# Expert units of 32 rows, four to a block, in a hybrid decoder step on one core

## The chip, the core and the metric

The kernel runs on one core of a Trainium2 chip. The metric is the time of one execution on the device, in microseconds (us), as the median of several runs. TensorE (PE) does the matrix products and VectorE (DVE), ScalarE (ACT), GpSimd (POOL) and SyncE (SP) the rest; each engine works through its own list of instructions and waits on semaphores. Here SP and POOL issue the transfers between HBM and the on-chip memory.

## The reference

One decoder layer over 2048 prompt tokens and 64 sample tokens, all in float32: projection, attention and a gated MLP, an output projection, then a mixture of experts and a final norm. Only the expert part matters for this change. Each of the 2112 tokens goes to two of 32 experts; each expert is a SwiGLU layer with two matrices of 1024x512 and one of 512x1024, 2 MB each.

```python
def hier_moe(h, w_rg, b_rg, w_re, b_re, w_eg, w_eu, w_ed):
    ...
    g_prob = jax.nn.softmax((t @ w_rg + b_rg).astype(jnp.float32), axis=-1)
    g_p, g_idx = lax.top_k(g_prob, 1)
    ...
    e_top, e_idx = lax.top_k(e_logits, TOP_K)
    gate = jax.nn.softmax(e_top, axis=-1) * g_p
    expert = g_idx * EXPERTS_PER_GROUP + e_idx
    y = routed_experts(t, expert, gate, w_eg, w_eu, w_ed)

def routed_experts(t, expert, gate, w_eg, w_eu, w_ed):
    ...
    def expert_block(args):
        xblk, e = args
        return (jax.nn.silu(xblk @ w_eg[e]) * (xblk @ w_eu[e])) @ w_ed[e]
    ...
    out = jnp.zeros((n_tok + 1, D_MODEL), t.dtype).at[row_tok].add(yb * row_w[:, None].astype(yb.dtype))
```

With the reference's inputs the 32 experts get 7 to 714 assignments each, 4224 in all: 714, 402, 374, 317, 282, 201, 168, 165, 164, 144, 133, 113, 104, 95, 88, 87, 78, 69, 64, 61, 59, 56, 55, 44, 42, 42, 27, 27, 21, 14, 7, 7.

## The kernel before

The program runs its stages one after the other: modulation and input projection, attention, output projection with the router logits (`project`), then `routing`, `experts` and `combine`. The stages before `routing` and the stage `combine` keep their work.

`routing` (L1748) turns the router logits into a list of work. The assignments of one expert are cut into **units** of 64 rows. The experts are ordered by their number of units, largest first, and their units are numbered in that order. Two units make a **block** of 128 rows, one **slot** for each: slot 0 takes the first half of the units in rising order, slot 1 the rest from the end. DVE works out in a long row of small dependent operations the units of each expert (L1926 to L1929, by comparing with all possible counts), where each expert's units start, the expert of every unit, a flag `fresh` for each slot and block that says whether its expert differs from the block before (L1957 to L1961), then for each assignment its block and row (L1964 to L1987), and from that one-hot matrices with which PE makes the table `row_token` of the token in each row (L1861). `routing` is a block of its own: no engine starts the next stage before all have ended this one.

`experts` (L2002) has a place for the weights of one expert per slot and kind: `wg`, `wu` and `wd`, 2 MB each, so six places. A place is not doubled: a new expert's gate weights can be loaded as soon as the last block's gate product is done. In each step b, PE does the gate and up products of block b (L2139), the transposes of the rows of block b+1 (`turn_x`, L2132), the down product of block b-1 (L2167) and the transposes of block b's hidden rows (L2155). The 64 rows of a slot are a narrow matmul of their own with their slot's weights, so a product of a block is 16 matmuls of 128x64 by 128x512. ACT moves products out of PSUM (x, SiLU, y), and DVE multiplies gate and up.

SP walks in order, for each b: `load_g(b)` when gate b-1 is done, `load_u(b)` when up b-1 is done, `load_d(b-1)` when down b-2 is done, then `store_y(b-2)` (L2079 to L2096). A load looks at the flag of each slot in turn: if fresh it issues the 2 MB transfer, else it only raises the semaphore. All of these run on one queue, q1. POOL fetches the rows of block b by an indirect DMA into `xg` (L2122), one buffer, on the queue q0; it waits until `turn_x(b-1)` has read the last rows. The results go from the buffer `y` to DRAM, from where `combine` gathers them.

Of the kernel before, what the change touches and what calls it, by code (L numbers as in the profile page):

```python
# [25 lines left out]
ds = bass.ds  # L26
# [25 lines left out]
UNIT = 64  # L52
NU = (2 * NTOK + NE * (UNIT - 1)) // UNIT
NB = 2 * -(-NU // 4)
# [6 lines left out]
W_IN_ORDER = (4, 3, 0, 1, 2)  # L61
SURE_BLOCKS = 2 * NTOK // P // 2 * 2
# [607 lines left out]
def constants():  # L670
# [22 lines left out]
    for b in range(DB):  # L693
# [17 lines left out]
        "c_uid": np.stack([np.r_[np.arange(NB), -1 - np.arange(NB)], np.r_[np.zeros(NB), np.ones(NB)]], 1).astype(f),  # L711
# [1040 lines left out]
def routing(nc, io, mem, r):  # L1752
# [8 lines left out]
    with ExitStack() as ctx:  # L1761
# [8 lines left out]
        MAXU = (NTOK + UNIT - 1) // UNIT  # L1770
# [4 lines left out]
        uid = sb("uid", [2 * NB, 2])  # L1775
# [17 lines left out]
        cmp_b = sb("rt_cmp_b", [P, NE, MAXU])  # L1793
# [3 lines left out]
        dest = [sb("rt_dest1", [P, T]), sb("rt_dest2", [P, T])]  # L1797
        unit = sb("rt_unit", [P, 2, T])
        late = sb("rt_late", [P, 2, T])
        blk = sb("rt_blk", [P, 2, T])  # L1800
        row = sb("rt_row", [P, 2, T])
        ge = sb("rt_ge", [P, 2, T, NU])
# [3 lines left out]
        half = sb("rt_half", [P, 1])  # L1806
        total = sb("rt_units", [P, 1])
        last_unit = sb("rt_last_unit", [P, 1])
        key = sb("rt_key", [P, NE])
        cmp_h = sb("rt_cmp_h", [P, NB])  # L1810
        turn = sb("rt_turn", [P, 2, T])
        be_of = sb("rt_be_of", [2 * NB, 1])
        be = sb("rt_be", [1, 2, NB])
        fresh = sb("rt_fresh", [1, 2, NB])
        cmp_e = sb("rt_cmp_e", [2 * NB, NE])
        cmp_l = sb("rt_cmp_l", [2 * NB, NE])
# [3 lines left out]
        params_in = sem("rt_params_in")  # L1820
        own = sem("rt_dve_own")
# [12 lines left out]
        with nc.Block() as block:  # L1834
# [4 lines left out]

            @block.scalar  # L1840
# [7 lines left out]
            def _(pe):  # L1848
# [8 lines left out]
                pe.transpose(ps_tok[0:1, 128:128 + 2 * NB], be_of[:], mem["ident"][0:2 * NB, 0:2 * NB]).then_inc(be_turned, 1)  # L1857
# [8 lines left out]
            def _(dve):  # L1866
# [70 lines left out]
                c.step(v.tensor_scalar(last_unit[:], total[:], -1.0, None, ALU.add))  # L1937
# [61 lines left out]
                c.link(v.tensor_copy(r["row_token"][:, 0:NB], ps_tok[:, 0:NB]))  # L1999

def experts(nc, io, dram, mem, r):  # L2002

# [6 lines left out]
    with ExitStack() as ctx:  # L2010
# [53 lines left out]
        with nc.Block() as block:  # L2064
            @block.sync
            def _(sp):
# [487 lines left out]
```

## Time and profile before

| | us |
|---|---|
| median of 3 runs | 3191.66 (3190.53 to 3197.08) |
| the profiled execution | 3193.67 |
| its span, first instruction to last | 3192.1 |
| in it: stages before routing | to 2019.4 |
| routing | 2019.4 to 2093.6 |
| experts | 2093.6 to 3078.2 |
| combine | 3078.2 to 3192.1 |

The span is what the profile divides up; 1.6 us of the profiled execution lie outside it. Times in the rows are us from the start of the span. In a row of an instruction the number after its start is how long it (or a merged run of xN of it) took, and the bracket is how long its engine sat idle before and what ended that. PEld is the loading of weights into PE, which runs beside PE's matmuls. SPq rows are transfers that SP issues.

### The profile page before, as it was taken

The page shows a single profiled execution, that of the slowest core. Times are in us where ns is not written, and L with a number is a line of the kernel's source. Part 1 is how long each engine was busy: PE and PEld are TensorE (multiplying, and loading weights), DVE is VectorE, ACT ScalarE, POOL GpSimd, SP SyncE. Part 2 cuts the span into 40 slices and gives each one's busy share as a digit, 9 for nine tenths or more (in the row PEclk, how much of TensorE's full clock was granted, in tenths as well). Part 3 has the DMA queues.
Part 4 walks back from the last instruction along what each step waited for, and adds up shares of the span by engine and source line. Part 5 has one row for each costly group of instructions (what it writes and reads, how often), then busy time and mean ns, then how long its engine had stood idle before and what let it go on. Part 6 is the DMA issues. An engine that isn't in the chain of part 4 may idle for free. (4 is left out here: it accounts for less than half of the span.)

```text
span 3192.1 us, 53908 instructions
## 1 busy us (share of the span) xinstructions
PE 2847.3 (89%) x17499; PEld 1452.0 (45%) x17499; DVE 1258.9 (39%) x2627; ACT 921.4 (29%) x2039; POOL 443.1 (14%) x780
## 2 busy tenths in 40 slices
PE   4999999996999999999996999269999999999930
PEld 1444444444666666666663555133333333333310
DVE  2333333325777777767763555610000000000019
ACT  0222222223666666666650111001110111111114
POOL 0000000001323332322320110000000000000015
PEclk8999999997999999999997999569999999999975
DMA  8322211106989888888865553069998676566659
GB/s 280 119 93 93 92 41 43 41 32 215 358 308 328 314 278 317 301 279 303 275 232 171 188 181 115 15 237 328 325 340 289 226 261 227 197 214 204 221 188 350
DMA packets 278951, 687.84 MB, mean 215 GB/s; under 512 B 29151, under 2 KB 30559, under 8 KB 278615
## 3 DMA queue, kind: packets, MB, share of 16 engines
q1 hardware_dynamic: 208558, 455.20, 42.0%
q0 software_dynamic: 64656, 219.07, 19.0%
q10 hardware_dynamic: 5528, 11.02, 1.0%
q8 instruction: 105, 1.72, 0.2%
q14 instruction: 104, 0.84, 0.1%
HBM read 604.28 MB, written 80.90 MB: 215 GB/s over the span
## 5 line engine op out<-in xcount | busy, mean ns | idle before, releaser
L472 PE MATMUL z<-w_in_sb,hT 128*128 128x512 f32 (+1 forms) x1360 | 600.2, 595 | 0.6 <-ACT hT L519 0.6
L472 PEld LDWEIGHTS z<-w_in_sb,hT 128*128 128x128 f32 (+1 forms) x1360 | 248.9, 187 | 303.4 <-issue 303.2
L1065 POOL DMA_DIRECT2D v_ring<-cache_v x512 | 277.1, 542 | 657.5 <-PE ps_o L1175 476.8
L2139 PE MATMUL e_gu<-wg,xT 128*64 128x512 f32 x1312 | 293.8, 601 | 14.4 <-DMA wg<-w_exp_gate 13.7
L2167 PE MATMUL e_y<-wd,ehT 128*64 128x512 f32 x1312 | 294.0, 601 | 13.3 <-DMA wd<-w_exp_down 13.3
L2139 PE MATMUL e_gu<-wu,xT 128*64 128x512 f32 x1312 | 293.3, 600 | 8.4 <-DMA wu<-w_exp_up 8.4
L1145 PE MATMUL ps_turned<-ident,k_ring 128*128 128x128 f32 x2048 | 278.3, 279 | 1.1 <-ACT kTs L1250 0.8
L1145 PEld LDWEIGHTS ps_turned<-ident,k_ring 128*128 128x128 f32 x2048 | 226.5, 142 | 73.7 <-issue 63.8
L2210 DVE TENSOR_TENSOR hh<-e_gu,sg 128x512 f32<-128x512 f32 x41 | 28.3, 691 | 583.2 <-PE e_gu L2139 583.2
L1250 ACT ACTIVATE kTs<-ps_turned 128x512 f32<-128x512 f32 x384 | 219.4, 599 | 117.4 <-PE ps_turned L1145 116.2
L1278 ACT ACTIVATE p_probs<-p_scores,neg_chunk_max 128x512 f32<-128x512 f32 (+3 forms) x320 | 196.5, 622 | 57.2 <-DVE neg_chunk_max L1405 56.0
L1404 DVE TENSOR_REDUCE chunk_max<-p_scores 128x2 f32<-128x1024 f32 (+3 forms) x160 | 170.3, 1065 | 45.2 <-PE p_scores L1187 41.8
L2139 PEld LDWEIGHTS e_gu<-wu,xT 128*64 128x64 f32 x1312 | 96.3, 139 | 198.9 <-issue 198.9
L2139 PEld LDWEIGHTS e_gu<-wg,xT 128*64 128x64 f32 x1312 | 92.2, 138 | 187.2 <-issue 186.3
L2167 PEld LDWEIGHTS e_y<-wd,ehT 128*64 128x64 f32 x1312 | 91.5, 138 | 186.7 <-issue 186.7
L1187 PE MATMUL p_scores<-kT,q_tile 64*128 64x512 f32 (+3 forms) x640 | 161.1, 581 | 12.7 <-ACT p_probs L1278 11.1
L2212 DVE COPY ehT<-e_h 128x512 f32<-128x512 f32 x41 | 28.3, 691 | 321.4 <-PE e_h L2155 321.4
L2184 ACT ACTIVATE xT<-e_x 128x1024 f32<-128x1024 f32 x42 | 43.0, 1023 | 378.8 <-PE e_x L2132 378.8
L1207 PEld LDWEIGHTS p_o<-V,aT 128*128 128x128 f32 x1088 | 127.3, 193 | 36.2 <-ACT aT L1293 16.5
L1207 PE MATMUL p_o<-V,aT 128*128 128x128 f32 x1088 | 138.1, 281 | 3.6 <-ACT aT L1293 1.6
L1156 PE MATMUL ps_s<-kTs,q_all 128*32 128x512 f32 x1024 | 135.8, 606 | 2.3 <-ACT kTs L1250 2.0
L2119 POOL CAST gather_idx<-row_token 128x1 int32 (+1 forms) x42 | 7.8, 185 | 935.7 <-PE e_x L2132 850.6
(330 smaller groups left out, 3194.1 us busy)
## 6 DMA issues: line engine op xcount, KB each, us to landing
v_ring<-cache_v POOLq DMA_DIRECT2D x512, 256.0 KB, 4.9
k_ring<-cache_k SPq DMA_DIRECT2D x512, 256.0 KB, 4.9
wg<-w_exp_gate SPq DMA_DIRECT2D x33, 2048.0 KB, 9.8
wu<-w_exp_up SPq DMA_DIRECT2D x33, 2048.0 KB, 11.5
wd<-w_exp_down SPq DMA_DIRECT2D x33, 2048.0 KB, 9.4
scratch_y<-y SPq DMA_DIRECT2D x41, 512.0 KB, 9.3
V<-w_ada SPq DMA_DIRECT2D x10, 2048.0 KB, 8.1
w_in_sb<-w_in SPq DMA_DIRECT2D x5, 2048.0 KB, 17.5
```

The source lines that it names most:

```text
L472: last = pe.matmul(z[0:R, c, :], hT[:, k, 0:R], w[:, k, c * 512:(c + 1) * 512], start=(k == 0), stop=(k == KD - 1))
L1065: eng.dma_start(ring[:, u, j, :], cache[0, ds(page, 1)].rearrange(layout)).then_inc(arrived[u], 16)
L1145: last = pe.transpose(turned("turn_k", n, h)[:, j * P:(j + 1) * P], k_ring[:, n % K_RING, j, h * P:(h + 1) * P], ident[:])
L1156: last = pe.matmul(ps_s[32 * h:32 * h + 32, :], q_cols(n // STEPS, h, second), kTs[:, n % 2, h, :], start=(second == 0), stop=(second == 1 ...
L1187: last = pe.matmul(ps_c[:, m, 0:width(g, c)], q[rows, i % 2, h, :], kT[rows, h, c * CW:c * CW + width(g, c)], start=True, stop=True)
L1207: last = pe.matmul(ps_v[:, 0:DV], aT[:, (n + c) % A_RING, j, :], V[:, 4 * c + j, h * DV:(h + 1) * DV], start=(c == 0 and j == 0), stop=(c ...
L1250: nc.scalar.activation(kTs[:, n % 2, h, :], turned("turn_k", n, h), ACT.Copy)\
L1278: nc.scalar.activation(p_slot(g, c, m), ps_c[:, m, 0:width(g, c)], ACT.Exp, bias=nm[:, g % 2, m, c:c + 1], scale=SCALE, accum_out=ls[:, g ...
L1404: chain.link(v.tensor_reduce(p_mx[:, :, c], ps_c[:, :, 0:wd], AX.X, ALU.max))
L2139: last = pe.matmul(ps_gu[rows, n, :], xT[:, k, rows], w[:, s, k, :], start=(k == 0), stop=(k == KD - 1), skip_group_check=True)
L2167: last = pe.matmul(ps_y[rows, half, :], hT[:, k, rows], wd[:, s, k, half * 512:(half + 1) * 512], start=(k == 0), stop=(k == KF - 1), skip ...
L2184: nc.scalar.activation(xT[:], ps_x[:], ACT.Copy).then_inc(xT_kept, 1)
```

## The change

Units are 32 rows and four make a block (`PARTS` = 4), with four slots and so twelve places of 2 MB for weights. The slots take the four quarters of the ordered units, all in rising order: unit u is in slot u // blocks. The routing works out the same tables by rounding (adding and taking away 1.5 x 2^23) in place of comparisons with all possible counts, and does the two assignments of a token together. As soon as the experts of the units are known, SP loads the gate and up weights of block 0 from within `routing`; the first step of `experts` loads only the down weights.

Since the places for weights take the memory, other buffers are shared: the result `y` is the buffer `xg` into which the rows are gathered, the hidden rows are multiplied in place, and `hh`, `hT` and tables lie in a buffer `keep` that earlier stages use for other things. The gather of block b therefore also waits for the store of the result of block b-3.

```diff
-UNIT = 64
+UNIT = 32
+PARTS = P // UNIT
 NU = (2 * NTOK + NE * (UNIT - 1)) // UNIT
-NB = 2 * -(-NU // 4)
+NB = 2 * -(-NU // (2 * PARTS))
...
+def load_expert(sp, dst, src, e, arrived):
+    sp.dma_start(dst, src[0, ds(e, 1)].rearrange("o (k p) n -> p (o k) n", p=P)).then_inc(arrived, 16)
...
+                sp.wait_ge(experts_known, 1)
+                first = [sp.value_load(r["unit_expert"][0:1, s * (NB + 2):s * (NB + 2) + 1], min_val=0, max_val=NE - 1)
+                         for s in range(PARTS)]
+                for name, src in (("wg", "w_exp_gate"), ("wu", "w_exp_up")):
+                    for s in range(PARTS):
+                        load_expert(sp, w[name][:, s], io[src], first[s], w[name + "_in"][s])
...
-                c.link(v.tensor_scalar(nb[:], off[:, T, :], 1.0 / UNIT, None, ALU.mult))
-                c.link(v.tensor_tensor(cmp_b[:], nb[:].unsqueeze(2).to_broadcast([P, NE, MAXU]),
-                                       iota[:, 0:MAXU].unsqueeze(1).to_broadcast([P, NE, MAXU]), ALU.is_gt))
-                c.link(v.tensor_reduce(nb[:], cmp_b[:], AX.X, ALU.add))
+                def whole(x):
+
+                    c.link(v.tensor_scalar(x, x, WHOLE, None, ALU.add))
+                    c.link(v.tensor_scalar(x, x, -WHOLE, None, ALU.add))
+
+                c.link(v.tensor_scalar(nb[:], off[:, T, :], 1.0 / UNIT, (UNIT - 1) / (2.0 * UNIT), ALU.mult, ALU.add))
+                whole(nb[:])
...
+                c.link(v.tensor_copy(r["unit_expert"][:].rearrange("p (s b) -> p s b", s=PARTS)[:, :, 0:NB], be[:]))
+                dve.sem_inc(experts_known, 1)
...
-                    c.link(v.tensor_scalar(unit[:, k, :], dest[k][:], 1.0 / UNIT, None, ALU.mult))
-                    c.link(v.tensor_tensor(ge[:, k], unit[:, k, :].unsqueeze(2).to_broadcast([P, T, NU]),
-                                           iota[:, 0:NU].unsqueeze(1).to_broadcast([P, T, NU]), ALU.is_ge))
-                    c.link(v.tensor_reduce(unit[:, k, :], ge[:, k], AX.X, ALU.add))
-                    c.link(v.tensor_scalar(unit[:, k, :], unit[:, k, :], -1.0, None, ALU.add))
...
+                c.link(v.tensor_scalar(unit[:], dest[:], 1.0 / UNIT, -(UNIT - 1) / (2.0 * UNIT), ALU.mult, ALU.add))
+                whole(unit[:])
...
-        wg = sb("wg", [P, 2, KD, DE])
-        wu = sb("wu", [P, 2, KD, DE])
-        wd = sb("wd", [P, 2, KF, D])
+        wg, wu, wg_in, wu_in = w["wg"], w["wu"], w["wg_in"], w["wu_in"]
+        wd = sb("wd", [P, PARTS, KF, D])
+        wd_in = [sem(f"wd_in{s}") for s in range(PARTS)]
...
-        sg = sb("sg", [P, DE])
-        hh = sb("hh", [P, DE])
-        hT = sb("ehT", [P, KF, P])
-        y = sb("y", [P, D])
+        hh = mem["keep"][:, 0:DE]
+        hT = mem["keep"][:, DE:2 * DE].rearrange("p (k t) -> p k t", k=KF)
+        y = xg
...
-                    for s in range(2):
+                    for s in range(PARTS):
                         at = ds(b + s * (NB + 2), 1)
                         fresh = sp.value_load(r["fresh"][0:1, at], min_val=0, max_val=1)
                         with sp.If(fresh == 1):
...
                 def step(b):
-                    load_g(b)
-                    load_u(b)
                     if not isinstance(b, int) or b >= 1:
+                        load_g(b)
+                        load_u(b)
+                    if isinstance(b, int) and b == 0:
+                        load_d(0)
+                    if not isinstance(b, int) or b >= 2:
                         load_d(b - 1)
                     if not isinstance(b, int) or b >= 2:
                         store_y(b - 2)
...
                 def gather(b):
                     waited(pool, xT_done, b)
+                    waited(pool, y_out, 16 * (b - 2))
                     pool.sem_inc(held_pool, 1)
...
                     for k in range(KD):
-                        for s in range(2):
+                        for s in range(PARTS):
                             rows = slice(UNIT * s, UNIT * (s + 1))
                             last = pe.matmul(ps_gu[rows, n, :], xT[:, k, rows], w[:, s, k, :],
...
-                    nc.scalar.activation(sg[:], ps_gu[:, 0, :], ACT.Silu).then_inc(sg_ready, 1)
+                    nc.scalar.activation(hh[:], ps_gu[:, 0, :], ACT.Silu).then_inc(sg_ready, 1)
```

In the rows of the order below, the name in a waits bracket is that of the earlier stage's semaphore whose number is used again.

**PE, one step of `experts`** (gate, up, rows of the next block, down of the last, hidden rows), before:

```order
L2139 MATMUL e_gu<-wg,xT 64x512 x16
L2139 MATMUL e_gu<-wu,xT 64x512 x16
L2132 MATMUL e_x<-ident,xg 128x128 x8
L2167 MATMUL e_y<-wd,ehT 64x512 x16
L2155 MATMUL e_h<-ident,hh 128x128 x4
```

and of the changed kernel:

```order
L2177 MATMUL e_gu<-wg,xT 32x512 x32
L2177 MATMUL e_gu<-wu,xT 32x512 x32
L2170 MATMUL e_x<-ident,xg 128x128 x8
L2205 MATMUL e_y<-wd,kept_between 32x512 x32
L2193 MATMUL e_h<-ident,kept_between 128x128 x4
```

The order of the step stands as it was; each product has twice as many matmuls of half the rows.

**POOL, the gathers of the first four blocks**, before (`qk_copied` is the number of `xT_done`, `ob_std` that of `idx_ready`):

```order
L2055 TENSOR_LOAD blocks_in_use
L2055 ISA x2
L2119 CAST gather_idx<-row_token 128x1
L2122 DMA xg<-scratch_h,gather_idx 128x1024 [waits ob_std]
L2119 CAST gather_idx<-row_token 128x1 [waits qk_copied]
```

and of the changed kernel, from the third gather on (`obT_ready` is the number of `xT_done`, `late_zeroed` that of `y_out`):

```order
L2157 CAST gather_idx<-kept_between 128x1 [waits obT_ready]
L2160 DMA xg<-scratch_h,gather_idx 128x1024 [waits qT_ready]
L2157 CAST gather_idx<-kept_between 128x1 [waits obT_ready,late_zeroed]
L2092 UNCONDITIONAL_BRANCH
L2093 COMPARE_AND_BRANCH
L71 ISA [waits obT_ready]
L2157 ISA [waits late_zeroed]
```

From block 3 on every gather stands behind two semaphores, the transposes of the last rows and the store of a result.

**SP, the end of `routing` and the start of `experts`**, before:

```order
L1838 DMA uid<-c_uid 100x2
L1834 UNCONDITIONAL_BRANCH
L2065 UNCONDITIONAL_BRANCH [waits barrier_Pool_Activation_PE_DVE_SP_release]
L2055 TENSOR_LOAD blocks_in_use
L2055 ISA x2
L2071 TENSOR_LOAD unit_fresh
```

and of the changed kernel (`z_done1` is the number of `experts_known`; three more loads of `unit_expert` and of `wg` like the ones shown are left out):

```order
L1861 DMA uid<-c_uid 84x4
L1864 TENSOR_LOAD unit_expert [waits z_done1]
...
L1772 DMA wg<-w_exp_gate 128x8x512
...
L1772 DMA wu<-w_exp_up 128x8x512 x4
L1857 UNCONDITIONAL_BRANCH
L2099 UNCONDITIONAL_BRANCH [waits barrier_Pool_Activation_PE_DVE_SP_release]
L2089 TENSOR_LOAD blocks_in_use
```

Eight transfers of 2 MB moved from behind the barrier that ends `routing` to ahead of it.

## Rows read from the trace of the kernel before

**Rows 1.** Busy time by stretch; last three columns: PE clock, DMA share, GB/s

```profile
2163.30:2500.00 336.70, 329.32 (x1555) 117.15 (x1556) 20.04 (x29) 38.20 (x44) 15.84 (x28) 0.98 0.90 316
2500.00:2750.00 250.00, 250.00 (x1202) 88.73 (x1200) 15.21 (x22) 29.08 (x33) 12.46 (x22) 1.00 0.68 231
```

**Rows 2.** Timeline, one step of `experts` without a wait: start, us, instruction

```profile
2482.69 1.09 PE L2132 MATMUL e_x<-ident,xg 128*128 128x128 f32 x8
...
2483.72 7.09 PE L2167 MATMUL e_y<-wd,ehT 128*64 128x512 f32 x32
...
2491.32 7.09 PE L2139 MATMUL e_gu<-wg,xT 128*64 128x512 f32 x32
...
2492.95 0.38 SPq L2096 DMA_DIRECT2D scratch_y<-y  x1
2498.24 7.04 PE L2139 MATMUL e_gu<-wu,xT 128*64 128x512 f32 x32
...
2505.20 1.09 PE L2132 MATMUL e_x<-ident,xg 128*128 128x128 f32 x8
```

**Rows 3.** Timeline, all four waits of PE for weights after 2163 us

```profile
2391.85 8.79 PE L2139 MATMUL e_gu<-wg,xT 128*64 128x512 f32 x32 [3.33 <-DMA wg<-w_exp_gate]
...
2402.68 8.78 PE L2139 MATMUL e_gu<-wu,xT 128*64 128x512 f32 x32 [2.05 <-DMA wu<-w_exp_up]
...
2437.00 8.78 PE L2167 MATMUL e_y<-wd,ehT 128*64 128x512 f32 x32 [2.00 <-DMA wd<-w_exp_down]
...
3065.50 8.75 PE L2167 MATMUL e_y<-wd,ehT 128*64 128x512 f32 x32 [11.33 <-DMA wd<-w_exp_down]
```

**Rows 4.** Timeline of attention, PE and PEld: matmuls of 32 columns

```profile
1004.05 1.92 PE L1156 MATMUL ps_s<-kTs,q_all 128*32 128x512 f32 x16
...
1004.05 0.16 PEld L1156 LDWEIGHTS ps_s<-kTs,q_all 128*32 128x32 f32 x8 [0.17 <-issue]
1004.51 0.13 PEld L1156 LDWEIGHTS ps_s<-kTs,q_all 128*32 128x32 f32 x4 [0.30 <-issue]
```

**Rows 5.** Tiles, in turn: wd 2448.3, store 2449.2, store 2875.7, gather 2462.5, gather 2485.0

```profile
DMA to landing us min/median/max: 8.8/8.8/8.8
...
DMA to landing us min/median/max: 9.2/9.2/9.2
...
DMA to landing us min/median/max: 2.6/2.6/2.6
...
DMA to landing us min/median/max: 4.3/4.3/4.3
...
DMA to landing us min/median/max: 8.2/8.2/8.2
```

**Rows 6.** Tile `unit_fresh`: SP's look at two stale slots, first and last start

```profile
L2071 SPq TENSOR_LOAD <-unit_fresh x2: 268/269/270, 2491.0 to 2491.9; - x2
```

**Rows 7.** Tiles wg and wu, first four loads: landing; ns to issue, first and last

```profile
DMA to landing us min/median/max: 10.1/12.4/14.7
...
L2074 SPq DMA_DIRECT2D wu<-w_exp_up x2: 2548/3758/4968, 2100.7 to 2104.9; - x2
...
DMA to landing us min/median/max: 18.0/18.9/19.7
```

**Rows 8.** Timeline, routing and the first blocks of `experts`

```profile
2056.89 0.18 DVE L1960 CAST unit_expert<-rt_be 1x50 int32<-1x50 f32 x1
...
2060.97 1.88 DVE L1971 TENSOR_TENSOR rt_ge<-rt_unit,iota 128x1649 f32<-128x1649 f32 x1
...
2078.62 14.75 PE L1861 MATMUL rt_ps_tok<-rt_oh_blk,rt_oh_row 128*128 128x50 f32 x68 [22.34 <-DVE rt_oh_blk L1996]
...
2093.42 0.20 DVE L1999 COPY row_token<-rt_ps_tok 128x50 f32<-128x50 f32 x1 [10.48 <-issue]
...
2113.47 6.89 PE L2139 MATMUL e_gu<-wg,xT 128*64 128x512 f32 x24 [10.41 <-DMA wg<-w_exp_gate]
...
2163.34 7.09 PE L2139 MATMUL e_gu<-wg,xT 128*64 128x512 f32 x32
```

More of the change, by code:

```diff
@@ L1749, in _, with expert_weights, sb, sem @@
                 logits(T - 1)
-def routing(nc, io, mem, r):
+def expert_weights(nc, ctx):
+    def sb(name, shape):
+        return ctx.enter_context(nc.sbuf_tensor(name, shape, F32))
+    def sem(name):
+        return ctx.enter_context(nc.semaphore(name))
+    return {
+        "wg": sb("wg", [P, PARTS, KD, DE]),
+        "wu": sb("wu", [P, PARTS, KD, DE]),
+        "wg_in": [sem(f"wg_in{s}") for s in range(PARTS)],
+        "wu_in": [sem(f"wu_in{s}") for s in range(PARTS)],
+    }
+def load_expert(sp, dst, src, e, arrived):
+    sp.dma_start(dst, src[0, ds(e, 1)].rearrange("o (k p) n -> p (o k) n", p=P)).then_inc(arrived, 16)
+def routing(nc, io, mem, r, w):
     with ExitStack() as ctx:
@@ new lines, in _ @@
+                c.link(v.tensor_reduce(part[:].rearrange("p k t -> p (k t)"), past[:], AX.X, ALU.add))
+                c.step(v.scalar_tensor_tensor(out=row[:], in0=part[:], scalar=float(UNIT), in1=row[:],
+                                              op0=ALU.mult, op1=ALU.add))
+                c.link(v.scalar_tensor_tensor(out=blk[:], in0=part[:], scalar=less[:, 0:1], in1=unit[:],
+                                              op0=ALU.mult, op1=ALU.add))
+                c.link(v.scalar_tensor_tensor(out=dest[:], in0=blk[:], scalar=float(P), in1=row[:], op0=ALU.mult, op1=ALU.add))
@@ L1989, in indicator @@
+                c.step(v.tensor_copy(r["dest"][:], dest[:]))
                 def indicator(x, n, k):
@@ L2159, in down @@
                     pe.wait_ge(hT_kept, b + 1)
-                    for s in range(2):
+                    for s in range(PARTS):
                         pe.wait_ge(wd_in[s], 16 * (b + 1))
@@ L2164, in down @@
                         for k in range(KF):
-                            for s in range(2):
+                            for s in range(PARTS):
                                 rows = slice(UNIT * s, UNIT * (s + 1))
@@ L2509, in program @@
         routed = {
-            "gate": sb("gate_weights", [P, 2, NT + 1]),
+            "gate": keep[:, 2 * DE:2 * DE + 2 * (NT + 1)].rearrange("p (k t) -> p k t", k=2),
             "dest": sb("dest_rows", [P, 2, NT + 1], I32),
-            "unit_expert": sb("unit_expert", [1, 2 * (NB + 2)], I32),
-            "fresh": sb("unit_fresh", [1, 2 * (NB + 2)], I32),
-            "row_token": sb("row_token", [P, NB + 2]),
+            "unit_expert": sb("unit_expert", [1, PARTS * (NB + 2)], I32),
+            "fresh": sb("unit_fresh", [1, PARTS * (NB + 2)], I32),
+            "row_token": keep[:, 2 * DE + 2 * (NT + 1):2 * DE + 2 * (NT + 1) + NB + 2],
             "blocks": sb("blocks_in_use", [1, 1], I32),
         }
-        routing(nc, io, mem, routed)
-        experts(nc, io, dram, mem, routed)
+        with ExitStack() as moe:
+            weights = expert_weights(nc, moe)
+            routing(nc, io, mem, routed, weights)
+            experts(nc, io, dram, mem, routed, weights)
         combine(nc, io, out, dram, mem, routed)
```

113 lines of the change are left out of this document (56 added, 57 removed).

## Prediction

> **What bounds the kernel now.** I read the busy times by stretch first: in the experts' stage PE is busy all the time at the full clock, 250.00 of 250.00 us, while DMA is 0.68 to 0.90 busy [rows 1]. The timeline of one step says what a block costs: from one set of row transposes to the next 2505.20 - 2482.69 = 22.51 us, with no gap for another engine [rows 2]. Waits for weights are few: after the first blocks there are four, 3.33 + 2.05 + 2.00 for the one block whose two slots change together, and 11.33 for the last down product; and each waited product ran 8.8 us and not 7.09, which is 1.7 more, the clock's price of a wait [rows 3]. So PE bounds the stage, block by block, and the transfers just fit beside it. Two things decide the change: how many blocks there are, and whether what it takes from the buffers still fits into 22.5 us.
>
> **Fewer blocks.** The tokens per expert give 82 units of 64, so 41 blocks, and 147 units of 32, so 37 blocks. 
> **The start.** The units' experts are known at 2057 [rows 8], a little earlier with the shorter arithmetic; SP's first load then goes out at about 2058. Loads in a row land 10.1 us after the first issue and then 5.4 to 6.6 us apart, and the queue takes only some two of them: SP was held 2.5 us at the third and 5.0 at the fourth, until 13 us after the first [rows 7]. So the eighth is issued at about 2058 + 13 + 4 x 5.6 = 2093, and SP, not DVE and PE, is the last at the barrier, where `routing` ended at 2093.6 before. What DVE saves (two comparisons of 1.88 us and two reductions like them [rows 8], some 11 us in all) is lost there; I cost it at nothing. But block 0's gate weights have landed by 2085 and the up weights by 2107. The gate product starts after gather and transposes at some 2104 and not at 2113.47, and nothing waits in the first two blocks: with one product at 8.8 us, as after the waits of [rows 3], the third gate starts at about 2144 and not 2163.34 [rows 8]. **-19** (bounds 0, if SP is held longer, and -30, if it is not held).
>
> **The shared buffer.** `y` is now `xg`, so the gather of block b+2 waits for the store of block b-1, and this is a new chain inside a step. I count from the end of the down product of b-1. PE goes on with 0.5 us of hidden rows, the gate and the up product, and wants the rows of b+2 at 2505.20 - 2490.81 = **14.4 us** [rows 2]. Meanwhile:
> - SP first does `load_d(b)`. A look at a stale slot takes 0.9 us [rows 6]; a load in slot 1 was issued 2.5 us after the down product's end (2448.3 after 2445.8) [rows 3, 5], so 1.6 for the fresh slot. A load in slot 3 goes out at 3 x 0.9 + 1.6 = 4.3.
> - It lands 8.8 later [rows 5], at 13.1. The store stands behind it on the same queue: issued 0.9 later it lands in 9.2, which is 1.3 behind the load; a store with nothing ahead lands in 2.6 [rows 5]. So 14.4.
> - POOL issues the gather 1.2 us after it is released (2485.0, transposes done at 2483.78) [rows 2, 5], at 15.6. It lands in 4.3 alone and in 8.2 beside a load [rows 5]: at 19.9 or 23.8.
>
> PE waits **5.5 us** where no gate load of block b+2 runs beside the gather, and **9.4** where one does (it is issued about 12 us into this span, so it does). Where no slot is fresh, the store is issued at 4.0, lands in 2.6 and the gather is in by 12.1 to 16.0: nothing, or under 2. Where two slots change, the second load adds 5.4 and its earlier slot takes off 0.9: about 10 and 13.9.
>
> How often follows from sorting the units into four quarters: 3, 4, 8 and 20 experts per slot, 35 loads of each kind (33 now). After block 0, 16 blocks have one fresh slot (the last of these, 35, counted with the end), six have two and block 36 has three. Of the other 15 singles, 12 have a fresh slot two blocks on and 3 do not; of the doubles four and two. 12 x 9.4 + 3 x 5.5 + 4 x 13.9 + 2 x 10 = **+205**. Each of these 21 waits costs the clock 1.7 [rows 3]: **+36**. Bounds: with every gather at 4.3 it is 62 less; with every gather 2 us later and the clock's price twice as long, 68 more.
>
> **The weights.** Waits of four slots raise no new cost by themselves: PE waits for the latest, and the pauses above let the queue run empty. Of block 11, the first double, I keep 5 us. The last block is dear: three down loads after the last-but-one down product, 1.6 + 8.8 + 2 x 5.6 = 21.6 less 0.5, plus 1.7, and six gate and up loads in a row before it, with about 14 us of waits: **+36**. Against that the four waits of before go, 18.7 + 4 x 1.7 = **-25.5**. Silu in place, the larger `fresh` tables and the buffers in `keep` cost nothing: ACT and DVE are idle most of a step. `combine` and the stages ahead are not touched.
>
> **The sum:** -90 - 19 + 205 + 36 + 5 + 36 - 25.5 = +147.5 on the profiled 3193.67; the median of the runs is 2 us lower, so **3339**.
>
> The trace also lets a rule be weighed. A 512 KB store took 2.6 us alone and 9.2 behind a load, a 2 MB load 8.8 [rows 5]. The Trainium skill, page "DMA: Bandwidth & Descriptors", section "Anatomy of one DMA", prices a transfer at about 2 us plus its bytes at 436 GB/s: by that, as an estimate, 3.2 us for 512 KB and 6.8 for 2 MB. The chain would then end at about 16.7, a wait would be 2.3 us and a double one 6.2, and the sum by that page would be near +15, a time near 3208, the low end of the second rival below. The trace disagrees for transfers that share the engines.
>
> **Rivals.**
> - *The chain fits.* If store and gather land within 14.4 us, PE never waits for rows. Then 205 + 36 go, but the double loads step in as the one of before did, 3.33 + 2.05 + 2.00 + 3 x 1.7 = 12.5 each [rows 3], six times 12.5, and 44 at the end: 3193.7 - 90 - 19 - 25.5 + 75 + 44 = **3178**, not slower. For it: a store and a gather with nothing beside them make it (12.1). Against it: 23 of 36 blocks have a load ahead of the store, which alone takes 13.1.
> - *Waits that feed on each other less.* A wait gives the queue time, so that the next block's loads are done earlier and the gather runs alone: all waits at 5.5 or less, down to 2. **3205 to 3280**. Against it: `load_g` is released by the gate product, which stands after the wait, so the loads move with it.
> - *Narrow matmuls that do not run side by side.* Loading one tile of weights would then lie on PE's path. The rows of attention show four in 0.43 us [rows 4], but over 16 records in a row, not 64. If four took 0.56 us in place of 0.43, each of 111 products would be 2 us longer, less the slack this gives to the rows: some **3480**. The Trainium skill, page "TensorE: Matmul & The Clock Gate", section "Part 3: Packing small matmuls", says that weight loads overlap running matmuls only if their row groups differ, which four column tiles over all 128 rows do not, and that four tiles gain 3.07-fold; by that the change would be much slower still. The trace speaks against that rule: eight loads hid in 0.16 us.
>
> **How the numbers follow.** Forecast, 3280 to 3398: 0.75. Smaller waits: 0.12. The chain fits: 0.07. Narrow matmuls or a longer chain, above 3398: 0.06. The range takes the forecast's whole span (down by 62 with every gather alone, up by some 60) and the nearer part of the smaller waits: 3262 to 3398. Only where the chain fits can it be faster. A measurement of this kernel can tell about 0.2% from no change; faster by over that 0.05, within it 0.03, slower 0.92.
>
> **What would show it.** Right: 37 blocks; gate, up and down products still 7.1 us where nothing was waited for; PE's idle time before the transposes of `xg`, put down to the DMA of `xg`, some 200 us in about 21 waits, each two steps after a fresh block; POOL's idle time ended by the store; the barrier of `routing` at about 2093 with SP last; a third gate near 2144. Wrong: idle time of PE before gate, up and down products in place of that (the chain fits), products of 9 us (narrow matmuls), or gathers that land in 4 us throughout.

## The result, and the profile after

The changed kernel takes **3330.3 us** (median of 4 runs, 3325.51 to 3336.89) against 3192.06 us of the kernel before on the same chip (4 runs, 3190.53 to 3197.08): a ratio of 1.0429, 95% interval 1.041 to 1.0448. It is 138 us slower; the forecast was 3339, inside a range of 3262 to 3398. The profiled run of after took 3336.89 us, its span is 3335.2 us (before 3192.1), so the two traces differ by 143.1 us.

The busy times by stretch, of after, answer to [rows 1]: from the third block's gate product to the last one's, and from there to the end of `experts`. The columns are the same.

```profile
2147.60:3155.00 1007.40, 814.81 (x6935) 266.75 (x6935) 47.02 (x68) 89.45 (x102) 38.49 (x68) 0.90 0.60 213
3155.00:3222.80 67.80, 34.75 (x272) 10.28 (x271) 2.08 (x3) 4.69 (x5) 1.13 (x2) 0.79 0.60 228
```

PE, which was busy through whole stretches before, now idles for 1007.40 - 814.81 = 193 us of the first row, and its clock is granted at 0.90 and not at 0.98 to 1.00. No other engine fills that time: ACT is busy for 89 us, POOL for 38, and the DMA engines for 0.60. An engine that idles while nothing else is full is waiting for a chain. The waits of PE and POOL in `experts` (total us, times, longest) name it:

```profile
PE e_x L2170 <- DMA xg<-scratch_h,gather_idx: 207.4, 24, 17.6
PE e_y L2205 <- DMA wd<-w_exp_down: 19.5, 1, 19.5
PE e_gu L2177 <- DMA wu<-w_exp_up: 8.7, 2, 6.8
PE e_gu L2177 <- DMA wg<-w_exp_gate: 3.5, 1, 3.5
...
POOL gather_idx L2157 <- DMA scratch_y<-xg: 984.3, 35, 38.1
```

PE waits for the rows of `xg`, and POOL, which issues their gather, waits for the store out of the same buffer. One step with the smallest common wait, from the timeline of after (PE, SP's queue and POOL; it answers to [rows 2]):

```profile
2237.50 7.07 PE L2205 MATMUL e_y<-wd,kept_between 128*32 128x512 f32 x64
...
2248.96 0.38 SPq L1772 DMA_DIRECT2D wd<-w_exp_down  x1
...
2249.88 0.37 SPq L2130 DMA_DIRECT2D scratch_y<-xg  x1
...
2251.98 7.05 PE L2177 MATMUL e_gu<-wu,xT 128*32 128x512 f32 x64
...
2260.18 0.95 POOL L2160 DMA_INDIRECT xg<-scratch_h,gather_idx  x1 [0.79 <-POOL gather_idx L2157]
...
2264.41 1.97 PE L2170 MATMUL e_x<-ident,xg 128*128 128x128 f32 x8 [5.38 <-DMA xg<-scratch_h,gather_idx]
2266.31 8.26 PE L2205 MATMUL e_y<-wd,kept_between 128*32 128x512 f32 x64
```

Read downwards: the down product ends at 2244.6. SP looks at the slots, and issues the one fresh load at 2248.96, 4.4 us later. The store follows at 2249.88. Its tile's landing time and, below it, the gather's:

```profile
DMA to landing us min/median/max: 9.1/9.1/9.1
...
DMA to landing us min/median/max: 4.2/4.2/4.2
```

So the store lands at 2258.97, the gather is issued 1.2 us later and lands at 2264.36, and PE, done with the up product at 2259.0, has idled for 5.38. A second price stands in the last two rows of the step: the transposes after the wait take 1.97 us and not 1.09, the down product 8.26 and not 7.07. PE's granted clock is 1.00 (2.4 GHz) while it works ahead of the wait, and 0.50 (1.2 GHz) from 2264.4 to 2268.3, after the wait. Where nothing was waited for, the three products take 7.05 to 7.07 us, as before: four narrow matmuls cost what two wider ones did.

### The profile page after: what moved, and what is told of

The parts are those of the page before. It is cut to its first block and busy times, and to the rows that moved or that the text cites. A ratio compares the mean times of both kernels' runs of the same rounds, so it can differ in the third digit from the quotient of the medians.

```text
span 3335.2 us, 61037 instructions
## 1 busy us (share of the span) xinstructions
PE 2798.6 (84%) x20620; PEld 1407.9 (42%) x20620; DVE 1242.9 (37%) x2603; ACT 911.7 (27%) x2027; POOL 435.7 (13%) x768
## 5 line engine op out<-in xcount | busy, mean ns | idle before, releaser
L2205 PE MATMUL e_y<-wd,kept_between 128*32 128x512 f32 x2368 | 292.8, 651 | 19.5 <-DMA wd<-w_exp_down 19.5
L2177 PE MATMUL e_gu<-wg,xT 128*32 128x512 f32 x2368 | 266.0, 602 | 5.3 <-DMA wg<-w_exp_gate 3.5
L2177 PE MATMUL e_gu<-wu,xT 128*32 128x512 f32 x2368 | 262.8, 596 | 8.7 <-DMA wu<-w_exp_up 8.7
L2170 PE MATMUL e_x<-ident,xg 128*128 128x128 f32 x304 | 61.0, 366 | 207.4 <-DMA xg<-scratch_h,gather_idx 207.4
L2248 DVE TENSOR_TENSOR kept_between<-e_gu,kept_between 128x512 f32<-128x512 f32 x37 | 25.6, 691 | 529.8 <-PE e_gu L2177 529.8
L2250 DVE COPY kept_between<-e_h 128x512 f32<-128x512 f32 x37 | 25.6, 692 | 523.4 <-PE e_h L2193 523.4
L1189 PE MATMUL p_scores<-kT,q_tile 64*128 64x512 f32 (+3 forms) x640 | 161.8, 583 | 12.7 <-ACT p_probs L1280 11.1
L2205 PEld LDWEIGHTS e_y<-wd,kept_between 128*32 128x32 f32 x2368 | 75.7, 119 | 212.8 <-issue 212.8
L2177 PEld LDWEIGHTS e_gu<-wu,xT 128*32 128x32 f32 x2368 | 77.5, 111 | 187.6 <-issue 187.6
L2170 PEld LDWEIGHTS e_x<-ident,xg 128*128 128x128 f32 x304 | 48.3, 189 | 240.1 <-DMA xg<-scratch_h,gather_idx 228.4
L2177 PEld LDWEIGHTS e_gu<-wg,xT 128*32 128x32 f32 x2368 | 74.4, 111 | 170.0 <-issue 167.5
## 6 DMA issues: line engine op xcount, KB each, us to landing
wu<-w_exp_up SPq DMA_DIRECT2D x35, 2048.0 KB, 15.4
```

The costliest lines, as they stand in the source:

```text
L1189: last = pe.matmul(ps_c[:, m, 0:width(g, c)], q[rows, i % 2, h, :], kT[rows, h, c * CW:c * CW + width(g, c)], start=True, stop=True)
L2170: last = pe.transpose(ps_x[:, k, :], xg[:, k * P:(k + 1) * P], ident[:])
L2177: last = pe.matmul(ps_gu[rows, n, :], xT[:, k, rows], w[:, s, k, :], start=(k == 0), stop=(k == KD - 1), skip_group_check=True)
L2205: last = pe.matmul(ps_y[rows, half, :], hT[:, k, rows], wd[:, s, k, half * 512:(half + 1) * 512], start=(k == 0), stop=(k == KF - 1), skip ...
```

## The experiments

**Theory A**: the time goes to the chain through the shared buffer, and what makes it too long is the store's place behind a 2 MB load. **Theory B**: four slots ask for more transfers at a time than the DMA engines carry, whatever the order. **Theory C**: the narrow matmuls, or the clock by itself. Each experiment is a change to the changed kernel, except e3, which is one to the kernel before.

### e1: the store on another queue

```diff
-                def store_y(b):
-                    sp.wait_ge(y_kept, b + 1)
-                    sp.sem_inc(held_sp, 1)
-                    sp.dma_start(dram["y"][ds(b * P, P), :], y[:]).then_inc(y_out, 16)
...
                     nc.scalar.activation(y[:].rearrange("p (a n) -> p a n", a=2), ps_y[:], ACT.Copy).then_inc(y_kept, 1)
+                    act.wait_ge(y_kept, b + 1)
+                    act.sem_inc(held_act, 1)
+                    act.dma_start(dram["y"][ds(b * P, P), :], y[:]).then_inc(y_out, 16)
```

SP's calls of `store_y` go too.

> The changed kernel, but the store of y is issued by ScalarE right after it has written y, on a queue of its own, and no longer by SyncE behind the down loads. Theory A (the shared buffer's chain costs the time: the store lands behind a 2 MB load on SyncE's queue, and the gather and so the transposes wait for it): the store no longer waits for the load ahead of it. It is issued about 1 us after the down product, takes between 2.6 us (alone, before) and some 6 beside a load, the gather another 1.2 to issue and 4.3 to 8.2 to land: 9 to 16.4 us after the down product, where PE wants the rows after 14.4. So the 22 waits for rows with 187 us fall to at most a few of 1 or 2 us, below 40 us in all, and with the clock's 2.2 us for each the time falls from 3330 by 130 to 160: 3170 to 3200, near or a little below the kernel before (3192). Theory B (the transfers of four slots as such no longer fit into a block: the DMA engines are short): the loads are the same, so the waits only move from the transposes to the gate, up and down products; the time stays within 3290 to 3335. Theory C (narrow matmuls or the lower clock by themselves): nothing changes, 3320 to 3335.

Measured: 3191.81 us (3184.52 to 3200.4, 10 runs), ratio to before 0.9995, interval 0.9982 to 1.0008. Theory A's figure. The same bytes move and the same products run, and 138 us are gone. PE's waits in `experts`, and the landing times of the stores of y (35 of them); below, of the 34 stores of after's steady blocks:

```profile
PE e_gu L2168 <- DMA wu<-w_exp_up: 41.0, 9, 8.6
PE e_y L2196 <- DMA wd<-w_exp_down: 38.3, 7, 20.6
PE e_gu L2168 <- DMA wg<-w_exp_gate: 21.7, 7, 8.6
PE e_x L2161 <- DMA xg<-scratch_h,gather_idx: 20.4, 4, 17.2
...
DMA to landing us min/median/max: 2.6/4.2/6.7
...
DMA to landing us min/median/max: 2.7/8.9/12.2
```

Of the 20.4 us for rows, 17.2 are the first gather, before there is anything to do; 3.2 are left of 187. A store on ScalarE's queue takes 2.6 us alone and at most 6.7 beside a load; of after's stores on SyncE's queue, the 22 that PE waited for stood behind loads and took 7.3 to 12.2. Both medians, 4.2 and 8.9, are over stores with and without a load. The Trainium skill, page "DMA: Bandwidth & Descriptors", section "Queues, rings and completion order", gives the reason: SyncE and ScalarE each have a row of rings on the same 16 DMA engines; within a ring the descriptors are consumed in order, and between rows an engine goes round robin, packet by packet. The trace agrees: beside a load the store shares (up to 6.7), behind it it queues (9.1 in the step above, where the load issued 0.9 us earlier took 8.8).

Theory B is not dead, though: the waits for weights rose from 19.5 + 8.7 + 3.5 = 31.7 us in 4 to 101.0 us in 23. That is what stands behind the chain.

### e2: the store ahead of the load, on the same queue

```diff
                     if not isinstance(b, int) or b >= 2:
-                        load_d(b - 1)
-                    if not isinstance(b, int) or b >= 2:
                         store_y(b - 2)
+                    if not isinstance(b, int) or b >= 2:
+                        load_d(b - 1)
```

> The changed kernel, but SyncE issues the store of a block ahead of the down loads of the next and not behind them; the queue stays the same. Theory A: the store is issued when y is written, about 1 us after the down product, with only loads of gate and up ahead of it that have mostly landed, so it lands in about 3 us, the gather is in by 9 to 13.5 us after the down product, ahead of the 14.4. The down loads go out about 1 to 2 us later than now; a load in slot 3 then lands by about 15 of the 22.5 us, and the up loads behind it later by as much. A second fresh slot makes gate or down products wait more than before. 3190 to 3235, above the run with ScalarE's store by 0 to 40. Theory B (transfers as such): 3290 to 3335. Theory C (narrow matmuls, clock): 3320 to 3335.

Measured: 3188.01 us (3186.53 to 3191.69, 10 runs), ratio 0.9985, interval 0.9976 to 0.9995. Two lines of the step change places, and 142 us are back. The expectation's lower end was 2 us too high, and its order was wrong: e2 was to be 0 to 40 us above e1 and is 4 below, with ranges that overlap. A step in its timeline, then the landing times of its store and its gather:

```profile
2254.41 0.38 SPq L2130 DMA_DIRECT2D scratch_y<-xg  x1
...
2258.32 0.95 POOL L2160 DMA_INDIRECT xg<-scratch_h,gather_idx  x1 [0.79 <-POOL gather_idx L2157]
2258.51 0.38 SPq L1772 DMA_DIRECT2D wd<-w_exp_down  x1
2260.41 7.05 PE L2177 MATMUL e_gu<-wu,xT 128*32 128x512 f32 x64
...
2267.39 1.09 PE L2170 MATMUL e_x<-ident,xg 128*128 128x128 f32 x8
...
DMA to landing us min/median/max: 2.7/2.7/2.7
...
DMA to landing us min/median/max: 8.5/8.5/8.5
```

The store is issued before the looks at the slots, lands 2.7 us later, and the gather, though it takes 8.5 us beside the down load, lands at 2266.79, before PE wants its rows. Transposes and products are back at 1.09 and 7.05 us. So neither another queue nor another buffer is needed: once the buffer is shared, the loss hangs on the place of the store. The edit does not clear every store: 7 of the 35 still stand behind gate and up loads of a block with two or three fresh slots and take 11.9 to 15.4 us, and 6.2 us of waits for rows are left in 5 besides the first gather's.

### e3: the kernel before, with only the sharing

```diff
-        y = sb("y", [P, D])
+        y = xg
...
                     waited(pool, xT_done, b)
+                    waited(pool, y_out, 16 * (b - 2))
```

> The kernel before (two slots of 64 rows), with only the shared buffer of the change: y is xg, and the gather of a block waits for the store of three blocks earlier. Theory A: a load of down weights stands ahead of the store in some 29 of its 41 blocks; with two slots the looks take 0.9 to 1.8 us less than with four, so a wait is 5 to 9 us less 1 to 2, with 2.2 each for the clock: 150 to 230 us on 3192, so 3340 to 3420, the waits put down to the DMA of xg at the transposes as in the changed kernel. Theory B (four slots) or C (narrow matmuls): the change's loss is not in the sharing, so 3190 to 3220.

Measured: 3412.87 us (3412.5 to 3417.13, 4 runs), ratio 1.0688, interval 1.067 to 1.0706: 221 us slower with 64 rows to a unit, two slots and no new routing. PE's waits for rows in it:

```profile
PE e_x L2133 <- DMA xg<-scratch_h,gather_idx: 181.3, 30, 11.3
```

One of the 30 is the first gather's, 7.5 us, which the kernel before has too; the other 29, as many as theory A counted, are 173.8 us, 6.0 each. Four slots and narrow matmuls are not needed for the loss. The sharing costs 221 us here and the store's place 142 in the changed kernel (e2) for about the same waits, 174 and 187 us: in the changed kernel waits for weights come up once those for rows are gone. In e2 they are 45.3 + 24.1 + 21.9 = 91.3 us against 31.7 in after; two slots had, after the first blocks, only the 18.7 of [rows 3].

### e4: y in a place of its own

```diff
-        y = xg
+        at_y = 2 * DE + 2 * (NT + 1) + NB + 2
+        y = mem["keep"][:, at_y:at_y + D // 4]
...
-                    sp.dma_start(dram["y"][ds(b * P, P), :], y[:]).then_inc(y_out, 16)
+                    sp.dma_start(dram["y"][ds(b * P, P), :].rearrange("p (a n) -> p a n", a=4),
+                                 y.unsqueeze(1).to_broadcast([P, 4, D // 4])).then_inc(y_out, 16)
...
-                    waited(pool, y_out, 16 * (b - 2))
...
-                    nc.scalar.activation(y[:].rearrange("p (a n) -> p a n", a=2), ps_y[:], ACT.Copy).then_inc(y_kept, 1)
+                    nc.scalar.activation(y, ps_y[:, 0, 0:D // 4], ACT.Copy).then_inc(y_kept, 1)
```

> The changed kernel, but y has a buffer of its own, of a quarter of its columns (no more fits), and the gather no longer waits for the store; the store writes that quarter four times, so it moves as many bytes as before, and three quarters of the result's columns are copies of the first. Everything else, the order on SyncE's queue too, stays. ScalarE's copy of y is shorter, which PE does not wait for. Theory A: PE's waits for rows go (187 us and 2.2 us of clock for each of 22), what is left are waits for weights of the blocks with two or three fresh slots: 3165 to 3200. Theory B (DMA engines short of four slots' loads): the same bytes move, so most of the waits come back at the gate, up and down products: 3270 to 3330. Theory C (narrow matmuls, clock): 3320 to 3335.

Measured: 3176.07 us (3170.44 to 3177.59, 4 runs), ratio 0.9948, interval 0.9931 to 0.9965; ScalarE's copy leaves out three quarters of y's columns. The order on SyncE's queue is that of the changed kernel, the store still lands behind the load, and nobody waits for that. PE's waits:

```profile
PE e_gu L2178 <- DMA wg<-w_exp_gate: 40.1, 12, 8.8
PE e_y L2206 <- DMA wd<-w_exp_down: 32.4, 7, 19.8
...
PE e_gu L2178 <- DMA wu<-w_exp_up: 17.9, 7, 6.5
PE e_x L2171 <- DMA xg<-scratch_h,gather_idx: 17.4, 1, 17.4
```

Only the first gather is left of the waits for rows. This is the prediction's rival "the chain fits" made real, and its price there was 3178.

### e5: the first weights issued late

```diff
-                sp.wait_ge(experts_known, 1)
-                first = [sp.value_load(r["unit_expert"][0:1, s * (NB + 2):s * (NB + 2) + 1], min_val=0, max_val=NE - 1)
-                         for s in range(PARTS)]
-                for name, src in (("wg", "w_exp_gate"), ("wu", "w_exp_up")):
-                    for s in range(PARTS):
-                        load_expert(sp, w[name][:, s], io[src], first[s], w[name + "_in"][s])
...
-                    if not isinstance(b, int) or b >= 1:
-                        load_g(b)
-                        load_u(b)
+                    load_g(b)
+                    load_u(b)
```

> The changed kernel with its first gate and up weights no longer issued from the routing: SyncE issues them as the first work of the experts' stage, as before the change. This measures the term of the start, -19. By the prediction (the early loads bring the third gate from 144 to 125 us after the start of the routing): the routing's barrier comes earlier, since SyncE is not held by its queue (row_token was ready 8 us before SyncE's eighth load was issued), but eight loads of 5.4 us each start only there, the gate weights land some 22 us after that and the up weights 22 us later; 15 to 25 us slower than the changed kernel, 3345 to 3356. If the early loads bring nothing, because SyncE holds the barrier: 3325 to 3335.

Measured: 3356.84 us (3355.49 to 3360.97, 4 runs), 26.5 us above the changed kernel and 1 us above the expectation's range. The first two gate and up products of this trace:

```profile
2111.94 8.72 PE L2169 MATMUL e_gu<-wg,xT 128*32 128x512 f32 x64 [21.19 <-DMA wg<-w_exp_gate]
2134.66 9.31 PE L2169 MATMUL e_gu<-wu,xT 128*32 128x512 f32 x64 [14.00 <-DMA wu<-w_exp_up]
```

21.19 + 14.00 us are waited for the eight loads in a row. The first gather is issued 12.7 us earlier than in after (2083.47 and 2096.14; the routing's own first products started 4.6 us earlier), so the early loads do hold the barrier for some 8 us, as the prediction had it; the 26.5 us are what they bring with this taken off.

### e6: no weights after the first block

```diff
                         with sp.If(fresh == 1):
-                            e = sp.value_load(r["unit_expert"][0:1, at], min_val=0, max_val=NE - 1)
-                            load_expert(sp, dst[:, s], src, e, arrived[s])
+                            if isinstance(b, int) and b == 0:
+                                e = sp.value_load(r["unit_expert"][0:1, at], min_val=0, max_val=NE - 1)
+                                load_expert(sp, dst[:, s], src, e, arrived[s])
+                            else:
+                                sp.sem_inc(arrived[s], 16)
```

> The changed kernel without the loads of expert weights after block 0: later blocks compute with the weights of block 0, so the two results of the sequence are wrong where a token's expert is another. The order on every queue, the sharing of the buffer and all products stay. Theory A (the store waits for the load ahead of it): with no load the store lands in 2.6 us and the gather in 4.3, 1 + 2.6 + 1.2 + 4.3 and four looks of 0.9 give 12 to 13 us after the down product, inside the 14.4: all waits for rows but the first go, and so do those for weights, 187 + 50 of clock + 34 at the end + 5, so 3050 to 3065. This is what the blocks and the start alone would give: 37 blocks of 22.5 us. Theory A', that the gather waits for the store whatever lies ahead of it: 22 waits become 35 of about 2 us, 3120 or more. Theory C (four narrow matmuls cost more than two wide ones): blocks longer than 22.5 us, which would show as products over 7.1 us.

Measured: 3060.01 us (3056.95 to 3064.65, 4 runs), 270 us below the changed kernel. From the third gate product to the last:

```profile
2140.00:2904.50 764.50, 764.50 (x6939) 248.55 (x6938) 47.02 (x68) 89.96 (x103) 38.65 (x68) 1.00 0.14 47
```

PE is busy without a gap at the full clock, 764.5 / 34 = 22.49 us for a block. The sharing alone, with no load ahead of the store, costs nothing, and four narrow matmuls cost nothing either: theory C falls. Of the 270 us some 142 are the store's place (e2), and the other 128 come with the loads themselves: e2's 91.3 us of waits for weights and 6.2 for rows, and the clock after them.

### e7 and e8: what is left

After e2 the waits are nearly all for weights in blocks with two or three fresh slots. The last block has three, one of them for a unit that doesn't exist (the 148th of 147, whose number finds no expert and so gets expert 0). e7, which has e2's order of store and load, holds that number at the last unit:

```diff
+                c.step(v.tensor_scalar(total[:], total[:], -0.5, None, ALU.add))
                 c.link(v.tensor_tensor(end[:], start[:], nb[:], ALU.add))
+                c.link(v.tensor_tensor(unit_id[:], unit_id[:], total[0:2 * NB, :].to_broadcast([2 * NB, 2]), ALU.min))
```

and e8 is e7 with the slots looked at from the other end:

```diff
-                    for s in range(PARTS):
+                    for s in reversed(range(PARTS)):
```

> The store ahead of the down loads, as in e2, and the number of a unit that does not exist (the 148th of 147) held at the last one, so that its slot keeps its expert in the last block and loads nothing: two loads of each kind there and not three. In e2 the last block waits 9.5 us for gate, 6.7 for up and 19.7 for down weights; each load lands some 5.4 us after the one ahead, so the gate wait goes down by up to 5.4, the down wait by 5.4 and the up wait by a part of 5.4. 10 to 16 us less than e2 (3188): 3172 to 3178, ratio to the kernel before 0.993 to 0.996. If the last block's waits come from the loads of the block ahead and not from the third load: no difference from e2.

> As e7, and SyncE looks at the four slots from the last to the first, since the last slot changes its expert 20 times and the first 3 times: a load in the last slot goes out after one look and not after four, 3 x 0.9 = 2.7 us earlier, in most of the blocks in which weights are waited for. What is left of waits is in blocks with two fresh slots, where the loads of three products, six of 5.4 us, do not fit into 22.5 us: there an earlier first load saves up to 2.7 once a block, six or seven blocks, 5 to 18 us. 3156 to 3172. If the queue is never empty in these blocks, the same time as e7.

Measured: e7 3171.72 us (3166.67 to 3177.49, 6 runs), ratio 0.9928, interval 0.9913 to 0.9942; e8 3158.47 us (3153.93 to 3159.7, 5 runs), ratio 0.9887, interval 0.9871 to 0.9902. e7 is 0.3 us under its expectation's range, e8 within it. Both beat the kernel before, by 21 and 35 us. The last block's waits, from the timelines of e2 and, below, of e7:

```profile
3005.50 9.53 PE L2177 MATMUL e_gu<-wg,xT 128*32 128x512 f32 x64 [8.96 <-DMA wg<-w_exp_gate]
3021.70 9.96 PE L2177 MATMUL e_gu<-wu,xT 128*32 128x512 f32 x64 [6.67 <-DMA wu<-w_exp_up]
...
3060.00 9.59 PE L2205 MATMUL e_y<-wd,kept_between 128*32 128x512 f32 x64 [19.73 <-DMA wd<-w_exp_down]
```

```profile
3008.27 8.77 PE L2179 MATMUL e_gu<-wg,xT 128*32 128x512 f32 x64 [3.56 <-DMA wg<-w_exp_gate]
3019.06 7.07 PE L2179 MATMUL e_gu<-wu,xT 128*32 128x512 f32 x64 [2.02 <-DMA wu<-w_exp_up]
...
3050.35 9.92 PE L2207 MATMUL e_y<-wd,kept_between 128*32 128x512 f32 x64 [15.21 <-DMA wd<-w_exp_down]
```

35.4 us of waits became 20.8, and that is 14.6 of the 16.3 us between e2 and e7. e8's other 13 us belong to the order of the looks, its only further edit: a load in the last slot waits for one look and not for four. In a block with that load alone, the down weights' load goes out 6.5 us after the end of the last down product in e7 (2306.89 to 2313.43) and 3.8 in e8 (2299.37 to 2303.20).

## Why the prediction was right, step by step

**Fewer blocks, -90: right.** 37 blocks, and 22.49 us each where nothing is waited for (e6). The rival of narrow matmuls falls with the same number. It was the Trainium skill's rule (page "TensorE: Matmul & The Clock Gate", section "Part 3: Packing small matmuls") that weight loads overlap running matmuls only where the row groups differ; in e6 all products are four column tiles over 128 rows, PE is busy for 764.50 of 764.50 us, and a product takes the 7.05 to 7.07 us that two column tiles took: the trace speaks against the rule, as the rows of attention did. The 3.07-fold gain that the prediction quotes from that section is the page's figure for four row tiles; for column tiles it has three tiles and 2.38-fold, and no run here measures a gain against the full array.

**The start, -19: right, for the reasons given.** The timeline of after around it (SP's loads; the copy that ends the routing's arithmetic, whose output `row_token` lies in `keep`; the first gather; two gate products):

```profile
2062.05 10.63 SPq L1772 DMA_DIRECT2D wg<-w_exp_gate  x4
2072.77 21.23 SPq L1772 DMA_DIRECT2D wu<-w_exp_up  x4
...
2085.85 0.20 DVE L2037 COPY kept_between<-rt_ps_tok 128x42 f32<-128x42 f32 x1 [10.75 <-issue]
...
2096.14 1.01 POOL L2160 DMA_INDIRECT xg<-scratch_h,gather_idx  x1 [0.90 <-POOL gather_idx L2157]
...
2106.44 9.68 PE L2177 MATMUL e_gu<-wg,xT 128*32 128x512 f32 x64 [1.11 <-ACT xT L2222]
...
2147.61 2.78 PE L2177 MATMUL e_gu<-wg,xT 128*32 128x512 f32 x24
```

DVE has the rows' tokens at 2085.85, 8 us ahead of SP, which is held by its queue until 2094.0 (predicted 2093). From the start of the routing (2022.8; 2019.4 before) to the third gate product it is 124.8 us against 143.9: -19.1. e5 shows that the early loads are worth more than this sum says, 26.5, since the same eight loads behind the barrier cost more than the four of before did: from the routing's first products to the third gate product it is 132.2 us in e5 (2036.40 to 2168.59) and 125.9 before (2037.41 to 2163.34).

**The waits for rows, +205 in 21: the mechanism right, the size 18 too high.** The groups of after by line, in the steady blocks, give 187.1 us, in 22 waits (busy time and mean ns of one, then idle time before):

```profile
L2205 PE MATMUL e_y<-wd,kept_between 128*32 128x512 f32 x2176 | 269.1, 651 | 0.0
...
L2170 PE MATMUL e_x<-ident,xg 128*128 128x128 f32 x272 | 55.8, 372 | 187.1 <-DMA xg<-scratch_h,gather_idx 187.1
```

The three predicted at 5.5 were 5.38, 5.53 and 5.81. The four at 13.9, after blocks with two fresh slots, were 11.84 to 13.19. The fourteen at 9.4 or 10 were 6.93 to 9.42, 8.3 in the mean. Three of these rows, one of the four and the two ends of the fourteen:

```profile
2644.69 1.97 PE L2170 MATMUL e_x<-ident,xg 128*128 128x128 f32 x8 [13.13 <-DMA xg<-scratch_h,gather_idx]
...
2732.18 1.97 PE L2170 MATMUL e_x<-ident,xg 128*128 128x128 f32 x8 [6.93 <-DMA xg<-scratch_h,gather_idx]
...
3144.43 1.97 PE L2170 MATMUL e_x<-ident,xg 128*128 128x128 f32 x8 [9.42 <-DMA xg<-scratch_h,gather_idx]
```

In twelve of the fourteen the gather ran beside a gate load and landed in 7.0 to 8.2 us, and I had taken 8.2 for all; the other two, after doubles, had it alone. The 22nd wait, 3.23, was not in the sum: no down load stood ahead of that store, but the two up loads of block 11, the first double (the store, issued at 2387.76, landed at 2398.80). The "smaller waits" rival was thus right in sign and small, 1 us a wait and not 4; its reason, that PE's pauses thin out the traffic, was not tested.

The estimate by the Trainium skill's price (page "DMA: Bandwidth & Descriptors", section "Anatomy of one DMA"), a time near 3208, did not come: the load took 8.8 us where it has 6.8, and the store behind it 9.1. The page gives that fit for transfers that GpSimd issues; here SP issued the loads and the stores.

**The clock, +36: mis-sized, +48.** I took 1.7 us a wait from waits before products. Here the wait is before the transposes, and they pay too: in the two rows above, 55.8 - 34 x 1.09 = 18.7 us of transposes and 269.1 - 34 x 7.09 = 28.0 us of down products, 46.7 for 22 waits, 2.1 each, and 1.1 more in a gate product. The two errors, -18 and +12, nearly cancel, which is luck.

**Block 11, +5; the end, +36; the old waits, -25.5.** Block 11 waits 3.5 + 1.9 us, 5.5. The end, from the last gate product on:

```profile
3155.41 7.07 PE L2177 MATMUL e_gu<-wg,xT 128*32 128x512 f32 x64
3169.25 9.05 PE L2177 MATMUL e_gu<-wu,xT 128*32 128x512 f32 x64 [6.76 <-DMA wu<-w_exp_up]
...
3209.24 9.53 PE L2205 MATMUL e_y<-wd,kept_between 128*32 128x512 f32 x64 [19.52 <-DMA wd<-w_exp_down]
```

and the last gate product of before:

```profile
3031.58 7.09 PE L2139 MATMUL e_gu<-wg,xT 128*64 128x512 f32 x32
```

To the end of the last down product it is 63.4 us, against 42.7 before (3031.58 to 3074.25), and 13.0 of those 42.7 were the last wait of [rows 3] with its clock, counted among the old waits: +33.7. The down wait was put at 21.1 and is 19.52. I did not see that one of the three loads was for a unit that doesn't exist; e7 shows that a third load is worth 16 us.

**The sum** of what was measured: -90 - 19.1 + 187.1 + 47.8 + 5.5 + 33.7 - 25.5 = +139.5; the stages ahead took 3.4 us longer and `combine` 1.5 less, which makes 141.4 of the 143.1 between the spans. The 3.4 us need not be the change's: with the same code ahead, the routing's first product stands 7.6 us earlier in e2 (2033.39) than in after (2040.95). The fast outcome that I gave 0.07, "the chain fits", needs a store that lands early, and the changed kernel has none in 22 steps; e4, at 3176.07, shows that its time, 3178, was sound, and e2 is 10 us above it. Where I stopped too early was in the kernel: I priced the store's place on the queue to the microsecond and did not say that moving one line would remove it.

## What to carry to other kernels

When two tiles are made to share a buffer, write down what now stands between the last reader and the next writer, and on which queue each transfer of that chain sits: a small store behind a large load pays for the load. A transfer that somebody waits for goes ahead of one that is needed later (here the down weights, needed 15 us after the last down product), or on another engine's queue. And a kernel whose bound is an unbroken engine turns each new wait into two prices, the wait and the clock after it.

## What was not expected of the hardware

- After a wait of 5 to 13 us at the transposes, both they and the next product ran slower, 1.97 for 1.09 and 7.5 to 9.2 for 7.07 us: 2.1 us a wait. Before products alone it had been 1.7 in the four waits of [rows 3].
- Loads in a row are 5.3 us apart (the four up loads of the start held SP for 21.23 us). A block with two fresh slots has six, some 32 us, an estimate from that distance, in a block of 22.5. The 98 us between e8 and e6 stand there: after the first blocks, all of e8's waits are in the six blocks with two fresh slots (51.9 us) and in the last block (21.7), and the clock is behind them. But the DMA engines are not full through such a block. Around block 18 of e8 (the columns of [rows 1]):

```profile
2500.00:2526.00 26.00, 20.92 (x192) 6.96 (x184) 1.38 (x2) 2.65 (x3) 0.00 (x0) 0.99 1.04 386
2526.00:2548.00 22.00, 21.60 (x172) 6.98 (x176) 1.38 (x2) 2.05 (x2) 1.14 (x2) 0.86 0.16 53
```

